# Selected-branch pages issued from two queues: half a group by SyncE, half by GpSimd

## The edit

Of each group SyncE issues the pages of two batches, and GpSimd those of the other two, in eight loops per layer with the page numbers loaded into GpSimd's own registers. GpSimd's transfers count on a semaphore of their own, `cr_late`, and TensorE waits for both. GpSimd now waits for the end of the projection (`wo_done`) ahead of its first store; the first two groups of keys stand between its first store and the others, the rest behind its last store.

```diff
--- before.py
+++ after.py
@@ -66,7 +66,7 @@
 WINS = (2, 4, 8, 16)
 
 NWI, NWO, NCR = 50, 22, 18
-CR_DMAS = 4 * NPG + 1 + 2 * 2 * NPG + 2 * 2 * NPG
+CR_DMAS = 4 * NPG + 1 + 2 * NPG + 2 * NPG
 
 CONST = {}
 _at = 0
@@ -224,6 +224,7 @@
         wi_full = [sem("wi_full0"), sem("wi_full1")]
         wo_full = [sem("wo_full0"), sem("wo_full1")]
         cr_full = [sem("cr_full0"), sem("cr_full1")]
+        cr_late = [sem("cr_late0"), sem("cr_late1")]
         wi_done, wo_done, cr_freed = sem("wi_done"), sem("wo_done"), sem("cr_freed")
         sil_ready, gu_freed = sem("sil_ready"), sem("gu_freed")
         y_ready, y_added, sq_ready = sem("y_ready"), sem("y_added"), sem("sq_ready")
@@ -301,7 +302,7 @@
 
             def load_half(l, a, h, src):
 
-                with sp.Fori(0, 4) as j:
+                with sp.Fori(0, 2) as j:
                     pages = nc.values_load_multi_w_load_instructions(
                         pt_sb[0:1, ds(4 * NPG * a + NPG * j + LOT * h, LOT)], engines=[mybir.EngineType.SP],
                         min_val=0, max_val=NPHYS - 1)[1]
@@ -393,7 +394,23 @@
                 nc.gpsimd.tensor_tensor(wi_lo[:, 0, :, :], WI[:, 0, :, :], wi_hi[:, 0, :, :].bitcast(F32),
                                         ALU.subtract).then_inc(first_split, 1)
 
+            def load_groups(l, first, src, a):
+
+                for h in range(2):
+                    pool.wait_ge(cr_freed, at(l, NCR, first + 1 + 2 * a + h))
+                    own(pool)
+                    with pool.Fori(2, 4) as j:
+                        pages = nc.values_load_multi_w_load_instructions(
+                            pt_sb[0:1, ds(4 * NPG * a + NPG * j + LOT * h, LOT)], engines=[mybir.EngineType.Pool],
+                            min_val=0, max_val=NPHYS - 1)[1]
+                        for n, page in enumerate(pages):
+                            pool.dma_start(CR[:, h, ds((LOT * j + n) * P, P)],
+                                           src[ds(l * NPHYS + page, 1), :, :].rearrange("o p n -> p (o n)")
+                                           ).then_inc(cr_late[h], 16)
+
             low_first(1)
+            pool.wait_ge(tab_loaded, 16)
+            own(pool)
             with pool.Fori(0, DEPTH) as l:
 
                 pool.wait_ge(x_ready, at(l, 24, 8 + 1))
@@ -407,8 +424,11 @@
                         low_wo(at(l, NCH + KD, p + 3) + 2 * i, p)
                 pool.wait_ge(pj_freed, at(l, 30, 30 + 5))
                 own(pool)
+                pool.wait_ge(wo_done, at(l, NWO, KD + NCH + 2))
+                own(pool)
                 lw = lambda t, n: t[ds(l, 1)].rearrange(n)
                 pool.dma_start(lw(o_pool_p, "o s n -> (o s) n"), pj[P - 15:P, NT - 1, C_P:C_P + 256]).then_inc(stored, 16)
+                load_groups(l, B, slc_k, 0)
                 ops = lw(o_pool_s, "o b s n -> (o b) s n")
                 pool.dma_start(ops[:, 0:11, :], lw(hist_rows, "o b s n -> (o b) s n")[:, 4:15, :]).then_inc(stored, 16)
                 pool.dma_start(lw(o_pool_s, "o b s n -> (o b) s n")[:, 11:15, :],
@@ -428,6 +448,9 @@
                 pool.wait_ge(gv_ready, at(l, 1, 1))
                 own(pool)
                 pool.dma_start(lw(o_gv, "o s n -> (o s) n"), pj[0:NS, NT, C_V:C_V + 256]).then_inc(stored, 16)
+                load_groups(l, B, slc_k, 1)
+                for a in range(2):
+                    load_groups(l, B + 6, slc_v, a)
                 for n in range(4):
                     pool.wait_ge(wm_rounded, at(l, 4, n + 1))
                     nc.gpsimd.tensor_tensor(wi_lo[:, n % 2, :, :], WI[:, n % 2, :, :],
@@ -713,7 +736,7 @@
                 pe.wait_ge(sk_freed, at(l, 8, 8 + 2))
                 pe.wait_ge(sm_dve, step(l, DVE_STEPS, "masked"))
                 own(pe)
-                pe.wait_ge(cr_full[0], 16 * at(l, CR_DMAS, 8 * NPG + 1))
+                pe.wait_ge(cr_full[0], 16 * at(l, CR_DMAS, 6 * NPG + 1))
                 for a in range(2):
                     for kind in range(2):
                         mm(PS[:, 5, 64 * kind + 32 * a:64 * kind + 32 * a + 32], Qblk[:, 4 * a:4 * a + 4, :, :, :],
@@ -739,7 +762,7 @@
                 c0 = C_KV + 512 + P
                 pe.wait_ge(sm_act, step(l, ACT_STEPS, "win_columns"))
                 own(pe)
-                pe.wait_ge(cr_full[1], 16 * at(l, CR_DMAS, 8 * NPG + 1))
+                pe.wait_ge(cr_full[1], 16 * at(l, CR_DMAS, 6 * NPG + 1))
                 for a in range(2):
                     mm(PS[:, 5, a * P:(a + 1) * P], new_pT[:, 0, a, :], pj[0:NS, NT, c0:c0 + P], True, False)
                     for c in range(NW):
@@ -755,7 +778,8 @@
                 if n == 0:
                     pe.wait_ge(sm_toact, step(l, TO_ACT_STEPS, "cp_scores"))
                     own(pe)
-                pe.wait_ge(cr_full[h], 16 * at(l, CR_DMAS, 4 * NPG + 2 * NPG * (a + 1)))
+                pe.wait_ge(cr_full[h], 16 * at(l, CR_DMAS, 4 * NPG + NPG * (a + 1)))
+                pe.wait_ge(cr_late[h], 16 * at(l, 4 * NPG, NPG * (a + 1)))
                 for q in range(2):
                     pe.wait_ge(sk_freed, at(l, 8, 2 * n + q + 1))
                     for j in range(4):
@@ -788,7 +812,8 @@
                 c0 = C_KV + 256 + P
                 pe.wait_ge(sm_act, step(l, ACT_STEPS, "slc_columns_7" if a else "new_columns"))
                 own(pe)
-                pe.wait_ge(cr_full[h], 16 * at(l, CR_DMAS, 8 * NPG + 1 + 2 * NPG * (a + 1)))
+                pe.wait_ge(cr_full[h], 16 * at(l, CR_DMAS, 6 * NPG + 1 + NPG * (a + 1)))
+                pe.wait_ge(cr_late[h], 16 * at(l, 4 * NPG, 2 * NPG + NPG * (a + 1)))
                 if h == 0:
                     mm(PS[:, 5, a * P:(a + 1) * P], new_pT[:, 1, a, :], pj[0:NS, NT, c0:c0 + P], True, False)
                 for c in range(LOT):
```

## What the kernel has to compute

```python
# cut to the sample side of the selected branch
past = pool_kv[page_table].reshape(B, -1, 2, N_KV_HEADS, HEAD_DIM)      # B = 8, 16 pages each
k = concatenate([past[:, :, 0], k_new]); v = concatenate([past[:, :, 1], v_new])
...
score = where(forced, FORCE_SCORE, where(blk <= cur, imp, -1.0))
_, idx = lax.top_k(score, 16)                       # 16 blocks of 64 rows for each query
s2 = einsum('btkgd,bktnd->bkgtn', q, kg) * SCALE    # kg, vg: the keys and values of those blocks
o_s = einsum('bkgtn,bktnd->btkgd', masked_softmax(s2), vg)
...
o = gate0 * o_c + gate1 * o_s + gate2 * o_w         # compressed, selected, window
```

## The kernel as it stood

| what | value |
|---|---|
| time, median of 3 runs | 3140.19 us (3138.5 to 3151.82) |
| the profiled execution's own time | 3141.96 us |
| its span in the profile | 3140.4 us |
| PE busy | 2699.4 us (86%) |
| DVE busy | 1010.3 us (32%) |
| ACT busy | 757.3 us (24%) |
| POOL busy | 327.2 us (10%) |
| mean granted clock of TensorE | 0.894 |
| DMA, mean | 85 GB/s |

### Its profile

One profiled execution on the slowest core, in us unless ns is written; L12 is line 12 of the kernel. 1 busy time (PEld: TensorE's weight loads), 2 busy tenths in 40 slices (PEclk: granted clock), 3 DMA queues, 4 the chain that ended last, 5 costly groups with the idle time before them and its releaser, 6 DMA issues.

```text
span 3140.4 us, 48600 instructions
## 1 busy us (share of the span) xinstructions
PE 2699.4 (86%) x17740; PEld 2394.5 (76%) x17740; DVE 1010.3 (32%) x1772; ACT 757.3 (24%) x1050; POOL 327.2 (10%) x121
## 2 busy tenths in 40 slices
PE   7999998993577979999889999979846879799995
PEld 7999786982244779999889987869713548799995
DVE  2221213252253452223232212240624435522414
ACT  2221001320132232223132210022201322322322
POOL 0000000420000120003210000013100002200133
PEclk9999999985578889999999999989755889899997
DMA  3223432122221112221222234311322211122221
GB/s 135 81 93 120 135 119 82 56 97 66 94 59 49 41 63 85 91 106 59 80 74 87 90 126 139 125 58 61 110 58 93 58 41 68 60 88 88 83 92 73
DMA packets 134777, 265.54 MB, mean 85 GB/s; under 512 B 15315, under 2 KB 113778, under 8 KB 115314
## 3 DMA queue, kind: packets, MB, share of 16 engines
q1 hardware_dynamic: 132770, 250.01, 23.6%
q0 software_dynamic: 1888, 13.94, 1.2%
HBM read 258.15 MB, written 14.24 MB: 87 GB/s over the span
## 4 chain that ended last, share of the span: by engine, by line
issue 86%; POOL 7%; PE 6%; DVE 1%; DVEq 0%; POOLq 0%; ACT 0%; ACTq 0%
PE PS L448 6%; POOL wo_lo L380 2%; POOL xs L387 2%; POOL wi_lo L433 1%; POOL wi_lo L393 1%; PE PS L594 0%; DVE H L1431 0%; DVEq L1279 0%; DVE H L1282 0%; DVE sm L1398 0%; DVE M L1425 0%; DVE H L1410 0%; DVE PR L1282 0%; ACT H L1019 0%; POOLq L386 0%
## 5 line engine op out<-in xcount | busy, mean ns | idle before, releaser
L448 PE MATMUL PS<-xs,wi_hi 128*128 128x272 f32 x5632 | 1072.3, 290 | 69.7 <-POOL xs L387 43.1
L448 PEld LDWEIGHTS PS<-xs,wi_hi 128*128 128x128 f32 x5632 | 892.9, 190 | 73.9 <-POOL xs L387 46.8
L448 PE MATMUL PS<-xs,wi_lo 128*128 128x272 f32 x3072 | 893.4, 291 | 0.0
L448 PEld LDWEIGHTS PS<-xs,wi_lo 128*128 128x128 f32 x3072 | 585.3, 191 | 0.0
L380 POOL TENSOR_TENSOR wo_lo<-WO,wo_hi 128x2816 fp32r<-128x2816 f32 x28 | 175.7, 6276 | 1777.0 <-ACT wo_hi L1019 1777.0
L448 PE MATMUL PS<-H,WO 128*128 128x272 f32 x1408 | 330.8, 397 | 5.5 <-DMA WO<-wo_dram 4.0
L448 PEld LDWEIGHTS PS<-H,WO 128*128 128x128 f32 x1408 | 268.9, 192 | 66.3 <-issue 11.1
L1282 DVE TENSOR_TENSOR wi_lo<-WI,wi_hi 128x2048 fp32r<-128x2048 f32 x84 | 192.5, 2292 | 387.4 <-ACT wi_hi L1019 387.4
L448 PE MATMUL PS<-wo_hi,xs 128*128 128x352 f32 x960 | 237.8, 327 | 36.0 <-POOL xs L387 29.7
L1019 ACT ACTIVATE wi_hi<-WI 128x2048 fp32r<-128x2048 f32 x89 | 170.4, 1915 | 287.4 <-DMA WI<-wi_dram 287.4
L448 PE MATMUL PS<-h_hi,wo_hi 128*128 128x272 f32 x704 | 205.4, 292 | 9.4 <-DVE h_lo L1282 9.4
(11 more groups left out here) (193 smaller groups left out, 2961.1 us busy)
## 6 DMA issues: line engine op xcount, KB each, us to landing
WI<-wi_dram SPq DMA_DIRECT2D x100, 1024.0 KB, 4.8
WO<-wo_dram SPq DMA_DIRECT2D x44, 1408.0 KB, 6.0
M<-cmp_t_dram SPq DMA_DIRECT2D x256, 128.0 KB, 2.3
M<-slc_k_dram SPq DMA_DIRECT2D x256, 64.0 KB, 1.9
M<-slc_v_dram SPq DMA_DIRECT2D x256, 64.0 KB, 1.8
o_win_s_dram<-win_rows_dram POOLq DMA_DIRECT2D x2, 4064.0 KB, 5.7
M<-win_k_dram SPq DMA_DIRECT2D x2, 2048.0 KB, 8.0
M<-win_v_dram SPq DMA_DIRECT2D x2, 2048.0 KB, 10.0
```

The lines of the kernel that those rows point to most:

```text
L448: return nc.tensor.matmul(out, lhsT, rhs, start=start, stop=stop, skip_group_check=True)
```

## Expected

SyncE's page issue was taken to bound the selected branch, TensorE the kernel elsewhere. Savings of 2 x 52 us on slc_k waits and 32 us on slc_v waits, 136 us, took 3140 to about 3004 us, range 2950 to 3085 us.

## On the chip

The kernel now needs 6.4% less time.

The kernel with the divided groups took 2945.8 us (median of 4 runs, 2939.7 to 2953.49) against 3139.93 us before (median of 4); the ratio is 0.9362 with a 95% interval of 0.9336 to 0.9388. That is 194 us less.

A forecast was written before the change was run, and what follows sets the result against it.

The forecast's parts named there:

- SyncE's pace of 1.2 us a page: Selected branch of the attention: SyncE's issuing, 38 us a group of 32 pages, is the limit; landing takes 1.9 us.
- what follows the attention: After the attention: the work is TensorE's own, so the gain made in the attention is kept.
- key term: Waits for slc_k pages, 145.8 us over both layers: earlier issue gives back about 52 us a layer.
- GpSimd's pace: GpSimd's half of a group: estimated 1.45 us a page, 23 us for 16 pages, setting the pace.
- second wrong step: GpSimd's queue: the large window store, some 45 us later, stands ahead of its third group, so not all is gained.
- value term: Waits for slc_v pages, 36.6 us over both layers: the new pace removes nearly all, about 32 us.
- matmul term: TensorE's own matmuls in the attention stretch: the forecast sum held no saving for them, 0 us.

## Review

### Why the prediction was right in kind and too small

**The main cause.** SyncE sent one page after the other at about 1.1 us each, of which the issue is 0.34 us and the rest register work for the address and the loading of page numbers, and TensorE stood for the last page of each group. When SyncE alone loaded the same bytes eight pages to a transfer, without the look-up, the kernel took 2938.16 us against 3150.2 us for the kernel before on that chip, with no wait for a page left; the divided kernel has the same ratio to the kernel before (0.9362 against 0.9334, intervals overlapping). So the pace of the issue set the waits, not the movement of the bytes. The division halves the pages that each queue has to send, and the waits fall from 197.2 to 10.1 us.

**Right: what bounds the stretch.** The prediction named SyncE's pace of 1.2 us a page as the limit, not the landing, and said that what follows the attention would keep the gain. Both held, the second but for 10.4 us that the profiled execution lost outside the two stretches. Only pages beside the large window store landed late, and with that store alone left out of the kernel before it took 22 us less. "Perfetto Trace Analysis" in the Trainium skill (DMA Optimizations) says that spreading transfers over the engines that can issue them may help where the making of descriptors is the bottleneck; here it gave 194 us, though the issues themselves filled only a part of SyncE's time (57.8 of 153.63 us for the keys of the first layer).

**Wrong: the size.** The forecast was 136 us less, 3004 us, with a range that ended at 2950 us; measured were 2945.8 us, 194 us less. The sum over the two stretches, in us saved:

| term | forecast | measured |
|---|---|---|
| waits for key pages (145.8 before) | 104 | 135.7 |
| waits for value pages | 32 | 51.4 |
| TensorE's own matmuls in the stretch | 0 | 27.1 |
| other waits that appear | 0 | -15.4 |
| sum | 136 | 198.8 |

The last two measured terms are differences of the stretches: busy time 516.58 - 489.45; idle time less the waits for pages, 260.05 - 197.2 = 62.85 before and 88.35 - 10.1 = 78.25 after.

*The key term* was the largest miss, 31.7 us: the prediction had SyncE and GpSimd through with the keys of the first layer at 780 to 790 us, where SyncE alone had ended at 834.55 us; they ended at 765.2 and 764.3 us. Half of that was there at the end of the second group, forecast for 727 us and reached at 717.0 us. Two steps of it were wrong. GpSimd's pace was put at 1.45 us a page, by adding SyncE's address time to a store's whole issue time. The trace after has 1.16 us from lot to lot. On GpSimd the register work for the next page runs while an issue of 0.54 us is under way, so that within a lot only 0.24 us lie between one issue and the next; SyncE does the two one after the other. Besides, the 1.2 us a page from which the address time was taken held the delay by the large window store: with that store left out, SyncE sent the same 128 pages in 141.28 instead of 153.63 us.

The second wrong step: the large window store, now ahead of the third group in GpSimd's queue, was to hold that group back at a price. It did hold it back: the 29 pages that both queues issued between 723 and 745 us landed up to 17.7 us after their issue. But TensorE waited only 1.1 us for the third group in the first layer and 9.0 us in the second, all the page waits that are left:

```profile
754.12 3.64 PE L471 MATMUL PS<-M,Qblk 128*32 128x512 f32 x16 [1.09 <-DMA M<-slc_k_dram]
...
2209.48 3.64 PE L471 MATMUL PS<-M,Qblk 128*32 128x512 f32 x16 [8.99 <-DMA M<-slc_k_dram]
```

Even with all stores put ahead of GpSimd's pages the kernel took 2943.23 us, a ratio of 0.9351 (0.9321 to 0.9381). Pages behind the store did arrive late there, 33.9 us of waits in all, but the time did not rise.

*The value term* was taken from one row. The page's group of matmuls on the values shows 36.6 us; the first matmul of a value group is another one, with the new rows as weights, and its 14.8 us stand in another group:

```profile
L448 PE MATMUL PS<-H 32*128 32x128 f32 x16 | 5.1, 409 | 14.8 <-DMA M<-slc_v_dram 14.8
```

All groups together are 51.4 us. With the keys divided and the values left to SyncE alone, 49.8 us of these waits remained and the kernel took 3021.64 us, 72 us over the full change by the ratios.

*The matmul term* was not in the sum at all. The same 64 matmuls on the second group of values show it, in the timeline of TensorE (start us, us, instruction, idle before). Before:

```profile
934.87 3.64 PE L448 MATMUL PS<-M,WI 128*32 128x128 f32 x64 [6.87 <-DMA M<-slc_v_dram]
```

After:

```profile
862.04 1.95 PE L471 MATMUL PS<-M,WI 128*32 128x128 f32 x64
```

Behind a wait of 6.87 us they took 3.64 us, without it 1.95 us. The granted clock of these two stretches of time is the first number behind the busy times, 0.50 before and 1.00 after:

```profile
934.87:938.51 3.64, 3.64 (x64) 2.97 (x64) 0.00 (x0) 0.00 (x0) 0.00 (x0) 0.50 0.06 17
...
862.04:863.99 1.95, 1.95 (x65) 1.68 (x64) 1.51 (x6) 1.05 (x3) 0.41 (x1) 1.00 0.26 74
```

TensorE's clock has two levels, 1.2 and 2.4 GHz; 0.50 is the lower and 1.00 the higher. Over the two whole stretches the granted clock, a mean, rose from 0.69 to 0.79 and 0.76 as the page waits went away. With the keys divided and the values left to SyncE alone, the first layer's stretch had 0.75 and 13.3 us more of matmul time. How much clock a wait costs is not settled: with all stores ahead of GpSimd's pages there were 23.8 us more of page waits and yet 16.6 us less of matmul time than after the change.

**What the change did not cost.** VectorE's busy time in the two stretches is 308.14 us before and 308.20 us after, although GpSimd now issues 128 pages in each layer beside it.

### What to carry to other kernels

When an engine waits for many small transfers, divide the time of the whole run of issues by their number: if the quotient is far above the issue itself and above what the bytes need (here 1.1 us a page at an issue of 0.34 us, with the DMA engines busy a fifth to a quarter of the time), the pace of the issuing engine is the limit, and a second queue or fewer, larger transfers are worth about the whole wait. Sum such a wait over all the groups that name the tensor, not over one row. And a wait that goes away on TensorE can be worth more than its length, since matmuls behind it may have run at a lower granted clock: here 187 us of page waits went with 27 us of matmul time, though one kernel with longer waits had less matmul time still.

### What the runs showed of the hardware that was not expected

With the window store of 4064 KB running beside them, the first 11 key pages before landed 12.7 us after their issue at the median; with the store left out the first 17 took 1.9 us, and the kernel was 22 us faster. Once the pages were divided, the store's place no longer showed in the time.
